# Attention as one sequence of 32 units with the projection in pieces between them, and the first pair's projection and the mask table inside the last DeltaNet head

## The edit

The attention units of all pairs become one sequence of 32. In unit n TensorE issues the scores of unit n+2, a first piece of the next pair's projection, the transposes of unit n, a second piece, and the product with v of unit n-1, now for 128 queries instead of 512. The softmax is normalised in place, without a buffer `pn` of its own. Pair 0's projection moves into the last DeltaNet head: q after the head's q-k products, k and half of v among the inversion steps, the rest of v after the second step of the scan, and the first two score tiles before the head's tail. VectorE builds the mask table inside that head too, in three parts that stand where the other heads have their convolutions. The buffers are laid out so that those which the last head still needs are not touched. The q and k projections of a later pair come as two products in each half of units 0 to 3; its v comes as eight products of 128 columns in each of units 4 to 7.

```diff
@@ buffers @@
-        qkv = [work.take(3, S) for _ in range(2)]
+        qkv, sz = [None, None], [None, None]
+        qkv[0] = work.take(3, S)
...
+        LAST_HEAD_FREE = work.at
...
-        pn = [work.take(S) for _ in range(2)]
-        prT = [work.take(TT, S)]
+        prT = [work.take(TT, P) for _ in range(2)]
@@ pool @@
-            deltanet_over(pool)
+            pool.wait_ge(s("silu_z"), BH)
+            pool.wait_ge(s("ss_ps"), BH)
+            pool.wait_ge(s("tail"), 8 * (BH - 1))
             pool.iota(t_i, ...)
@@ TensorE @@
+            def pair_k(p, part, k):
+                if k == 0:
+                    ...
+                m = mm(bank(part), wcols[p % 2][:, part, k, :], hT[:, k, :], k == 0, k == KD - 1)
+                if k == KD - 1:
+                    m.then_inc(s("proj_qka"), 1)
+
+            def pair_v(p, t):
+                if t == 0:
+                    pe.wait_ge(s("qkva_ready"), 3 * p + 1)
+                for k in range(KD):
+                    last = mm(tiles_of(0)[:, t, :], hT[:, k, t * P:(t + 1) * P], wcols[p % 2][:, 2, k, :],
+                              k == 0, k == KD - 1)
+                if t == TT - 1:
+                    last.then_inc(s("proj_va"), 1)
+
+            def proj_pair(p, u, half):
+                if u < 4:
+                    at = 4 * (u % 2) + 2 * half
+                    for k in (at, at + 1):
+                        pair_k(p, u // 2, k)
+                elif half == 0:
+                    pair_v(p, u - 4)
+
+            def values(n):
+                ...
+                pe.wait_ge(s("prT_ready"), n + 1)
+                for j in range(TT):
+                    last = mm(ps[cols, 6 + hh, t * P:(t + 1) * P], va[p % 2][:, j, cols], prT[n % 2][:, j, :],
+                              j == 0, j == TT - 1)
+                last.then_inc(s("pv_ps"), 1)
@@ TensorE, head @@
                 if nxt:
                     proj_qkv(hn, i_n, bn, 0)
+                else:
+                    for kk in range(KD):
+                        pair_k(0, 0, kk)
...
+                    elif n == 3:
+                        for kk in range(KD):
+                            pair_k(0, 1, kk)
+                    elif n == 5:
+                        for t in range(2):
+                            pair_v(0, t)
...
                 if nxt:
                     proj_z(hn, bn)
+                else:
+                    for t in range(2, TT):
+                        pair_v(0, t)
                 scan(2)
                 scan(3)
+                if not nxt:
+                    scores(0)
+                    scores(1)
@@ TensorE, attention @@
-            def pair(p, i, b, nxt):
-                ...
-            pairs(pe, pair)
+            UNITS = 2 * TT * PAIRS
+            for n in range(UNITS):
+                p, u = divmod(n, 2 * TT)
+                if n + 2 < UNITS:
+                    scores(n + 2)
+                if p < PAIRS - 1:
+                    proj_pair(p + 1, u, 0)
+                pe.wait_ge(s("pn_ready"), n + 1)
+                if n >= 2:
+                    pe.wait_ge(s("prT_ready"), n - 1)
+                for j in range(TT):
+                    last = nc.tensor.transpose(tiles_of(4 + n % 2)[:, j, :], pr[n % 2][:, j * P:(j + 1) * P],
+                                               ident[:, :])
+                last.then_inc(s("prT_ps"), 1)
+                if p < PAIRS - 1:
+                    proj_pair(p + 1, u, 1)
+                if n:
+                    values(n - 1)
+            values(UNITS - 1)
@@ ScalarE: evac_pair(0, 0), (0, 1), (0, 2) inside the last head; in attention @@
+                if u == 0 and p:
+                    evac_pair(p, 2)
...
+                if n:
+                    evac_prT(n - 1)
+                if u in (2, 4) and p < PAIRS - 1:
+                    evac_pair(p + 1, u // 2 - 1)
@@ VectorE, head @@
                 if nxt:
                     conv(hn, 0)
+                else:
+                    distances()
...
                     if n == 4 and nxt:
                         conv(hn, 1)
+                    elif n == 4:
+                        pattern(1)
...
                 if nxt:
                     conv(hn, 2)
+                else:
+                    pattern(2)
+                    log_counts()
@@ VectorE, attention @@
+            for n in range(UNITS):
+                p, u = divmod(n, 2 * TT)
+                softmax(n)
+                if n:
+                    normalise(n - 1)
+                ...
+                if u == TT + 2:
+                    pv_out(p, 0)
+                if u == 2 and p:
+                    pv_out(p - 1, 1)
```

More of the change, by code:

```diff
@@ L164, in build @@
         cv = work.take(3, S)
-        qkv = [work.take(3, S) for _ in range(2)]
+        qkv, sz = [None, None], [None, None]
+        qkv[0] = work.take(3, S)
         sq = work.take(2, S)
         zr = work.take(S)
-        sz = [work.take(S) for _ in range(2)]
+        sz[0] = work.take(S)
+        LAST_HEAD_FREE = work.at
+        qkv[1] = work.take(3, S)
+        sz[1] = work.take(S)
         k_tok = work.take(TT, P)
@@ L205, in build @@
         work.at = 0
+        qa, ka, va = [work.take(S)], [work.take(S)], [work.take(TT, P)]
         dist = work.take(DW)
         lnc = work.take(DW)
[L208 to L214, removed]
-        sc = [work.take(S) for _ in range(2)]
-        pr = [work.take(S) for _ in range(2)]
-        pn = [work.take(S) for _ in range(2)]
-        prT = [work.take(TT, S)]
+        t_c, t_a, t_b = work.take(DW), work.take(DW), work.take(DW)
+        t_j, a_i, t_i = t_c.bitcast(I32), t_a.bitcast(I32), t_b.bitcast(I32)
+        bias = [t_c, t_a]
+        assert work.at <= LAST_HEAD_FREE
+        sc = [work.take(S) for _ in range(2)]
+        pr = [t_b[:, 0:S], work.take(S)]
+        qa.append(work.take(S))
+        ka.append(work.take(S))
+        va.append(work.take(TT, P))
+        prT = [work.take(TT, P) for _ in range(2)]
+        assert work.at <= 2 * KD * S + PAIRS * S
         slope = sb("slope", [P, AH])
@@ L347, in heads @@
                 step(h, h // 2, h % 2, h < BH - 1)
-        def pairs(eng, step):
-            for p in range(PAIRS):
-                step(p, p // 2, p % 2, p < PAIRS - 1)
         YB_H_SPLIT, YA_SPLIT, WOUT_SPLIT, BIAS_SPLIT = 8, 9, 9 + KD, 9 + KD + 1
@@ L684, in proj_z @@
                 last.then_inc(s("proj_z"), 1)
+            def pair_k(p, part, k):
+                if k == 0:
+                    if part == 0:
+                        pe.wait_ge(s(f"wcols_loaded{p % 2}"), pair_cols(p // 2))
+                    if p == 0:
+                        if part == 0:
+                            pe.wait_ge(s("raw_ready"), 3 * BH)
+                        else:
+                            pe.wait_ge(s("z_raw"), BH)
+                            pe.wait_ge(s("scalars_ready"), 9 * (BH - 1) + 1)
+                    else:
+                        pe.wait_ge(s("qkva_ready"), 3 * p - (1 if part else 0))
+                m = mm(bank(part), wcols[p % 2][:, part, k, :], hT[:, k, :], k == 0, k == KD - 1)
+                if k == KD - 1:
+                    m.then_inc(s("proj_qka"), 1)
@@ new lines, in scores @@
+            def scores(n):
+                p, u = divmod(n, 2 * TT)
+                hh, t = divmod(u, TT)
+                rows = slice(ADH * hh, ADH * hh + ADH)
+                if u == 0:
+                    pe.wait_ge(s("qkva_ready"), 3 * p + 2)
+                if n >= 2:
+                    pe.wait_ge(s("sc_ready"), n - 1)
+                mm(bank(2 + n % 2), qa[p % 2][rows, t * P:(t + 1) * P], ka[p % 2][rows, :]).then_inc(s("sc_ps"), 1)
+            def values(n):
+                p, u = divmod(n, 2 * TT)
+                hh, t = divmod(u, TT)
+                cols = slice(ADH * hh, ADH * hh + ADH)
+                if u == 0:
+                    pe.wait_ge(s("qkva_ready"), 3 * p + 3)
+                if t == 0 and p:
+                    pe.wait_ge(s("yaT_ready"), 2 * p + hh - 1)
+                pe.wait_ge(s("prT_ready"), n + 1)
[3 more added lines that the diff above has]
+                last.then_inc(s("pv_ps"), 1)
@@ L844, in _ @@
             heads(pe, head)
[L847 to L873, removed]
-                if n >= 2:
-                    pe.wait_ge(s("sc_ready"), n - 1)
-                mm(bank(2 + u % 2), qa[b][rows, t * P:(t + 1) * P], ka[b][rows, :]).then_inc(s("sc_ps"), 1)
-            def pair(p, i, b, nxt):
[L879 to L903, removed]
@@ L1150, in squares, with evac_pair @@
                 A(sq, qkv[b][:, 0:2, :], ACT.Square).then_inc(s("sq_ready"), 1)
+            def evac_pair(p, part):
+                b = p % 2
+                if part < 2:
+                    se.wait_ge(s("proj_qka"), 2 * p + part + 1)
+                else:
+                    se.wait_ge(s("proj_va"), p + 1)
+                if part == 0:
+                    A(qa[b], bank(0), ACT.Copy, scale=ADH ** -0.5).then_inc(s("qkva_ready"), 1)
+                elif part == 1:
```

(149 more changed lines are left out.)

25 lines of the change are left out of this document (4 added, 21 removed).

## The program it belongs to

```python
# S = 512 tokens, D_MODEL = 1024, 8 attention heads of 64, 8 DeltaNet heads of 128
def block(x):
    h = rms_norm(x, norm1_w)
    proj = h @ w_in
    qa, ka, va, qkv_b, z_b, a_f, a_b, b_f, b_b, gate_a, gate_b = split(proj)
    y_a = dilated_attention_branch(qa, ka, va)
    y_b = gated_deltanet_branch(qkv_b, z_b, a_f, a_b, b_f, b_b, ...)   # two directions
    merged = sigmoid(gate_a) * (y_a @ w_branch_a) + sigmoid(gate_b) * (y_b @ w_branch_b)
    x = x + merged @ w_out
    x = x + moe_ffn(rms_norm(x, norm2_w), ...)                         # top 4 of 32
    return rms_norm(x, norm_f_w)

def dilated_attention_branch(q, k, v):
    # (window, dilation) = (128, 1), (512, 4), (2048, 16); each with its own softmax
    # over keys with |i - j| <= reach and (i - j) a multiple of the dilation,
    # scores q.k / 8 - slope[h] * |i - j|; the three outputs are merged by a
    # softmax over their log-sum-exps. One softmax with log(count of patterns
    # that allow the key) added to the score gives the same result.
    ...
```

## Where the time went without the edit

| what | value |
|---|---|
| time, median of 3 | 2452.9 us (2448.48 to 2458.11) |
| profiled execution: its own time, its span | 2451.17 us, 2449.4 us |
| TensorE matmul busy | 2175.8 us (89%) |
| VectorE busy | 1624.6 us (66%) |
| ScalarE busy | 1168.7 us (48%) |
| granted TensorE clock, mean | 0.919 of full speed |
| last DeltaNet head | 623 to 675 us |
| projection of pair 0 and mask table | 675 to 702 us |
| attention units of the four pairs | 702 to 920 us |

### Profiler output for the unedited kernel

How to read it: one execution, slowest core, us unless ns; L and a number is a source line. 1 busy time by engine, 2 the same in 40 slices (tenths; PEclk the granted TensorE clock), 3 DMA queues, 4 the chain that set the end, 5 groups by cost and what they waited for, 6 DMA issues and landing times.

```text
span 2449.4 us, 32891 instructions
## 1 busy us (share of the span) xinstructions
PE 2175.8 (89%) x12925; PEld 1654.2 (68%) x12925; DVE 1624.6 (66%) x1757; ACT 1168.7 (48%) x1086; POOL 181.9 (7%) x222
## 2 busy tenths in 40 slices
PE   6888888889788889998789999999999999999980
PEld 4666666666644337877468887878877877878860
DVE  2355545544553343334588899899889888889884
ACT  2322223222322222223357777777767777777761
POOL 1011011100100000000010011100101100101002
PEclk8988988889877879997789999999999999999995
DMA  3111101110011112353279999999999999999974
GB/s 107 36 35 35 36 1 36 35 27 4 25 26 26 31 30 61 90 178 118 95 292 363 377 373 374 377 371 376 374 360 375 371 363 366 376 364 381 370 282 181
DMA packets 164498, 495.95 MB, mean 202 GB/s; under 512 B 11895, under 2 KB 85751, under 8 KB 131607
## 3 DMA queue, kind: packets, MB, share of 16 engines
q1 hardware_dynamic: 152887, 452.72, 51.0%
q0 software_dynamic: 6912, 25.17, 2.7%
q10 hardware_dynamic: 4608, 16.78, 1.7%
HBM read 473.66 MB, written 20.97 MB: 202 GB/s over the span
## 4 chain that ended last, share of the span: by engine, by line
PE 42%; DVE 25%; DMA 20%; issue 7%; ACT 7%; DVEq 0%; SPq 0%; POOL 0%; POOLq 0%; ACTq 0%
PE ps L631 40%; DVE w L1794 14%; DMA arena<-in_w_gate_up_dram 12%; DMA arena<-in_w_down_dram 6%; ACT w L1323 5%; DVE xgT L1886 1%; DVE xs L2001 1%; PE ps L891 1%; DVE arena L1873 1%; DVE mx L1694 1%; DVE arena L1691 1%; DVE arena L1904 1%; DVE arena L1633 0%; DVE arena L1558 0%; DVE actT L1890 0%
## 5 line engine op out<-in xcount | busy, mean ns | idle before, releaser
L1794 DVE TENSOR_TENSOR w<-arena,w 128x2048 fp32r<-128x2048 f32 x384 | 869.5, 2286 | 136.1 <-ACT w L1323 135.1
L1323 ACT ACTIVATE w<-arena 128x2048 fp32r<-128x2048 f32 x384 | 733.9, 1916 | 337.9 <-DMA arena<-in_w_gate_up_dram 217.4
L631 PE MATMUL ps<-w,xgT 128*128 128x512 f32 x3072 | 723.4, 394 | 1.2 <-DVE w L1794 1.0
L631 PE MATMUL ps<-arena 64*64 64x64 f32 (+4 forms) x5856 | 643.9, 287 | 28.7 <-DVE arena L1567 7.7
L631 PEld LDWEIGHTS ps<-w,xgT 128*128 128x128 f32 x3072 | 572.9, 189 | 140.5 <-issue 17.0
L631 PEld LDWEIGHTS ps<-arena 64*64 64x64 f32 (+2 forms) x5856 | 421.8, 159 | 221.3 <-issue 163.7
L631 PE MATMUL ps<-w,actT 128*128 128x512 f32 x1536 | 365.7, 395 | 28.8 <-DVE w L1794 13.9
L631 PEld LDWEIGHTS ps<-w,actT 128*128 128x128 f32 x1536 | 287.0, 190 | 95.4 <-DVE w L1794 22.1
L572 POOL TENSOR_TENSOR waited<-ones 128x1 f32<-128x1 f32 x65 | 46.3, 713 | 1505.8 <-PE ps L999 1013.4
L1554 DVE TENSOR_TENSOR arena<-arena,ps 128x256 f32<-128x256 f32 x64 | 26.9, 421 | 97.5 <-PE ps L631 97.5
L1732 DVE TENSOR_TENSOR cols_lo<-arena,cols_hi 128x1024 fp32r<-128x1024 f32 (+1 forms) x32 | 34.7, 1092 | 80.8 <-ACT cols_hi L1272 80.8
(11 more groups left out here) (274 smaller groups left out, 1968.3 us busy)
## 6 DMA issues: line engine op xcount, KB each, us to landing
arena<-in_w_gate_up_dram SPq DMA_DIRECT2D x256, 1024.0 KB, 7.1
arena<-in_w_down_dram SPq DMA_DIRECT2D x128, 1024.0 KB, 7.0
arena<-in_w_in_dram SPq DMA_DIRECT2D x60, 512.0 KB, 5.2
expert_rows<-arena ACTq DMA_DIRECT2D x32, 512.0 KB, 8.4
arena<-in_w_branch_b_dram SPq DMA_DIRECT2D x8, 512.0 KB, 6.1
arena<-in_w_out_dram SPq DMA_DIRECT2D x2, 2048.0 KB, 7.8
xs<-in_x_dram SPq DMA_DIRECT2D x4, 512.0 KB, 5.1
arena<-in_w_branch_a_dram SPq DMA_DIRECT2D x8, 256.0 KB, 5.6
```

Of the source, the lines that this page charges most:

```text
L631: return nc.tensor.matmul(o, lhsT, rhs, start=start, stop=stop, **kw)
L1323: A(w_hl[b][0], w_raw[b], ACT.Copy).then_inc(s(f"hi_ready{b}"), 1)
L1794: V.tensor_tensor(w_hl[b][1], w_raw[b], w_hl[b][0].bitcast(F32), ALU.subtract)\
```

## Expected

TensorE was taken to bound the kernel from 702 to 920 us. Gains of 45 us in the first three pairs, 6 in the last and about 6 in front, summed to 57, off 2453 gave 2396 us, range 2370 to 2422.

## Measured

The kernel now needs 2.4% less time.

| | before | after |
|---|---|---|
| time, median of 4 runs | 2450.7 us (2443.2 to 2458.1) | 2391.7 us (2387.8 to 2395.9) |
| ratio | 1 | 0.976 [0.9724, 0.9795] |
| profiled execution: its own time, its span | 2451.2 us, 2449.4 us | 2387.8 us, 2386.0 us |
| mean granted TensorE clock | 0.919 | 0.934 |
| last DeltaNet head ends | 675.0 us | 702.9 us |

The gain lies between the last DeltaNet head and the merge of the branches. Both traces agree to 0.1 us up to the last head's first steps (638.26 and 638.19 us), and the merge starts 58.6 us earlier. From the merge's first conversion to the end, which the change does not touch, it is 1529.1 us before and 1524.3 after; over the eight traces shown here this part takes between 1524.3 and 1535.8 us, so these traces can't tie the other 4.8 us between the two spans to the change.

A forecast was written before the change was run, and what follows sets the result against it.

The forecast's parts named there:

- What bounds attention: From 702 to 920 us TensorE sets the path; its work hardly changes, while waiting and perhaps half-speed work go.
- The clock in the first three pairs: Attention's first three pairs: granted clock near 0.9, 45 us each instead of 60, 45 us gained.
- The full-speed sum of work: A pair in attention: projection about 21 us, scores and v work about 7 each, transposes about 5, together 40.
- the units without the projection: Score products, work with v and transposes of a pair in attention: 19 us of work at full speed.
- The last pair: Attention's last pair, with no projection to fill its gaps: 32 us expected instead of 38, 6 gained.
- The front: Last DeltaNet head to first unit: 27 us behind the head go, the head grows 20 to 22; about 6 gained.
- the mask work: In the last DeltaNet head: 17.6 us on VectorE, partly exposed, above all nine ahead of the third scan step.
- Three projections: In the last DeltaNet head: three projections cost about 17 us.
- The way to the other side: Attention's denser stream stays at half clock, pair about 77 us, kernel 2495 us; slower by over 0.5% has chance 0.03.

## Review

### Why the prediction was right, and which of its terms were off

The prediction said 2396 us, with a range from 2370 to 2422, and 57 us of gain. The kernel took 2391.7 us, 59 less than before. The direction and the mechanism in attention were right. The terms were off in opposite directions: up to the merge's start attention gave 62.1 us where 51 were expected, and the work ahead of it lost 3.5 where 6 were to be gained. So it is partly luck that the sum, 57 us, came out so close.

**What bounds attention.** It said that TensorE sets the path there, that its work hardly changes, and that the change takes away waiting and half-clock work. So it is: a middle pair went from 61.2 to 42.5 us. Before, TensorE was busy 53.7 of those 61.2 us at a granted clock of 0.78; after, 42.5 of 42.5 at 1.00. So 7.5 us of the 18.7 are idle time gone, and 11.2 are nearly the same work at the higher clock: a score product of 512 columns took 2.07 us at the half clock and takes 1.12 at the full one, four transposes 1.11 and 0.60. This is the main cause of the measured outcome: the first three pairs, about 18 us each, give 54.4 us, and the last pair gives 7.7.

**The clock in the first three pairs.** It assumed 0.9, hence 45 us a pair and 45 us gained. The clock was 1.00 and the gain 54.4 us. The full-speed sum of work, given as 40 us, measured 42.5; the units without the projection, put at 19 us, are 21.3 of it (8 of 2.66 us, in the kernel with the projection in one block). The Trainium skill, page "TensorE: Matmul & The Clock Gate", section "A second HAM failure mode: psum-queue depth-cycling", tells of a kernel whose TensorE idles briefly between groups of matmuls, often enough to move between its two clocks. The traces agree so far: both levels in the pair that had 7.5 us of idle time in pieces, 2.4 GHz throughout in the one that had none. But idle time alone doesn't account for the lower level, since the same pair before has ten microseconds without a gap at 1.2 GHz (last section).

**The last pair.** It expected 32 us where 38 were, 6 us less. From the first transposes of that pair to the merge it went from 34.5 to 26.8 us, 7.7 less. Some of this is chance: with the old front the same units, with nearly the same waits, took 24.2 us at a clock of 1.00, and here 26.8 at 0.87.

**The front, where the prediction failed.** It said that about 6 us are gained by moving pair 0's projection and the mask table into the last head, since the head would grow by 20 to 22 us and 27 go behind it. The head grew by 28.0 us (35.0 to 63.0 from the same point), the first softmax step came 1.1 us later, and the first transposes 3.5 us later. With the front alone the kernel took 2452.7 us, a ratio of 0.9996 [0.998, 1.0011]; with the attention sequence and the old front it took 2389.3 us, no more than with both. The mis-sized term is the mask work. Three projections had been put at 17 us and, with the distances, measured 18.5; 3 to 5 us had been left for the mask, though the text itself named nine us of it ahead of the third scan step. With two patterns and the logarithm left out, 14.0 us of VectorE work, the head was 9.5 us shorter. The scan is a chain between TensorE and VectorE, each step waiting on the last, and what VectorE does between two steps delays the second but for what TensorE does there. Of the nine us ahead of the third scan step 5.6 lay open, and of the five at the last inversion step 0.4. The other 3.6 us are a cost that the prediction had put at nothing: TensorE waits for the mask work, and steps that hold none of it run slower. The last two scan steps took 7.9 us at a clock of 0.60, where they took 6.0 at 1.00 without that work, and 6.1 in the kernel before. That the wait brings the clock down is inferred from this pair of traces; the slow steps are in all four traces with the whole mask work in the head.

**The way to the other side.** A denser stream held at half clock, 2495 us, didn't come about: in the changed kernel pairs 1 and 2 have a clock of 1.00 and pair 0 has 0.93. Its price was too low, too: it went with 77 us for such a pair, and 40 us of full-speed work are 80 at half clock.

**What in the attention sequence did it.** The prediction did not separate the parts of the sequence, but the runs do. With the new front, the look-ahead of scores across pairs alone gives 2431.6 us; with the product with v made in every unit as well, 2400.6 us; with the projection in pieces too, 2391.7 us. From the other end, the projection in pieces, alone in the kernel before, gives 2410.6 us. In the traces the first three are worth 20, 32 and 7 us in this order, but the pieces alone 45. So the parts overlap. With the projection in one block and small products, TensorE is busy for 42.3 of 42.8 us in pair 1, and with the pieces alone for 42.7 of 44.2, both at or near full clock. Either one fills the stream between the transposes of two units, and the second way of filling it finds little left.

What stays open: which property of the stream sets the clock. It isn't idle time alone, as the last section shows. With the new front the units start 2.5 us slower from the first softmax step on, with the clock at 0.51 there; that the waits in the last head's tail are the reason was not tried by itself.

### What to carry to other kernels

Where an engine alternates between short steps that wait on others and one long block of independent work, count the block as filler: spread it, or hand out some other product in small parts so that each step has work behind it. The gain is the idle time plus what the granted clock gives back, here 7.5 and 11.2 us of 61, and the second part must be sized from rows at both clocks. Ways of filling the same gaps don't add up; size the second with the first in place. Work that is moved into a chain of short dependent steps costs its own length less what the other engine has to do at that place, here 5.6 of 9.1 us at one place and 0.4 of 4.9 at another. It can also cost clock in the steps behind it, here 3.6 us. So put it where its engine has a wait of that length, and count the stretch that it leaves against the stretch that grows.

### What the runs showed of the hardware

The granted clock can stay at half in a stream without gaps. In the kernel before, TensorE has no idle time over 0.1 us from 765.11 to 775.36, in units of one score product (64 rows of the array) and four transposes. The granted clock of that stretch is 0.50, so all of it runs at 1.2 GHz:

```profile
765.11 1.11 PE L891 MATMUL ps<-ident,arena 128*128 128x128 f32 x4 [1.91 <-DVE arena L1717]
766.15 2.07 PE L631 MATMUL ps<-arena 64*128 64x512 f32 x2
...
772.24 2.07 PE L631 MATMUL ps<-arena 64*128 64x512 f32 x2
774.25 1.11 PE L891 MATMUL ps<-ident,arena 128*128 128x128 f32 x4
```

Units of the same two kinds, with gaps, also ran at the full clock. In the kernel with the look-ahead alone they follow a product with v, and keep the full clock across waits of 0.65 and 1.24 us; it is at the half behind the next wait, of 1.58 us:

```profile
763.00 0.66 PE L927 MATMUL ps<-ident,arena 128*128 128x128 f32 x4 [0.65 <-DVE arena L1747]
763.59 1.12 PE L631 MATMUL ps<-arena 64*128 64x512 f32 x2
765.95 0.66 PE L927 MATMUL ps<-ident,arena 128*128 128x128 f32 x4 [1.24 <-DVE arena L1747]
766.54 1.12 PE L631 MATMUL ps<-arena 64*128 64x512 f32 x2
769.24 1.11 PE L927 MATMUL ps<-ident,arena 128*128 128x128 f32 x4 [1.58 <-DVE arena L1747]
```

With the projection in one block and the small product with v in each unit, the same units are found at half clock at the start of attention, and the clock rises after that product joins in. TensorE at that kernel's first units:

```profile
706.65 2.07 PE L632 MATMUL ps<-arena 64*128 64x512 f32 x2
708.65 1.11 PE L932 MATMUL ps<-ident,arena 128*128 128x128 f32 x4
709.69 2.92 PE L632 MATMUL ps<-arena 128*64 128x128 f32 x10
712.54 0.66 PE L932 MATMUL ps<-ident,arena 128*128 128x128 f32 x4
713.12 2.14 PE L632 MATMUL ps<-arena 128*64 128x128 f32 x10
```

From 712.54 on four transposes take 0.66 us and a score product with the small product 2.14, with no projection in sight, and the granted clock is 1.00 up to 720.5. The Trainium skill, page "TensorE: Matmul & The Clock Gate", section "Part 1: The HAM clock gate (the "warmup" mystery)", says that activity releases the throttle; the ten gapless microseconds at 1.2 GHz differ from it if activity means that instructions follow each other without a break, and the measurement decides. Which part of the units makes the difference was not tried by itself.
